# A two-layer f32 trunk: who splits the projection weights, and in which steps the stick-breaking pairs do their side work

### What is the reference?

```python
ada = silu(c) @ w_ada[i] + b_ada[i]                  # shift, scale, gate
h = rms_norm(x, g_pre[i]) * (1 + scale) + shift
u = h @ w_in[i]                                      # q, k, v and z
logits = einsum('bhqd,bhsd->bhqs', qb, k) * scale    # layer 0
log_beta = log_sigmoid(logits)
log_keep = where(strict, log_beta - logits, 0)
between = cumsum(log_keep, reverse=True) - log_keep
weights = where(strict, exp(log_beta + between), 0)
y = einsum('bhqs,bhsd->bhqd', weights, v)
y = (y * silu(z)) @ w_out[i]
x = x + gate * rms_norm(y, g_post[i])
```

### What was edited?

In the loop over the pairs, VectorE makes the weight remainders instead of GpSimd, one instruction for a kind instead of four. The splits, the packing of heads and the summing of w_ada get steps of their own from tables. The values of a pair are turned at step 4 instead of 3, after a quarter of the step's share of the projection instead of ahead of the whole. The last pair takes its tiles from the widest to the narrowest, the output projection its tokens in the same order; its weights are loaded in parts as z sets the memory free, split from step 2 on (high parts) and 5 on (remainders), and multiplied from step 9 instead of 12. The gate columns are turned inside the last pair instead of behind it.

```diff
-    outp = [OutProjection(nc, m, sb, 0)]
-    outp.append(OutProjection(nc, m, sb, 1, outp[0]))
+    outp = [OutProjection(nc, m, sb, 0, (6, 7, 4, 5, 2, 3, 0, 1))]
+    outp.append(OutProjection(nc, m, sb, 1, tuple(range(NT)), outp[0]))
...
-    def split_lo(self, pool, pair, kind):
+    def split_lo(self, engine, pair, kind):
         s = kind % 2
-        pool.wait_ge(self.hi_done, done(4 * pair + kind))
-        for k in range(0, KT, 2):
-            ks = slice(k, k + 2)
-            ins = self.nc.gpsimd.tensor_tensor(self.m["w_lo"][s][:, ks, :], self.m["w_raw"][s][:, ks, :],
-                                               self.m["w_hi"][s][:, ks, :].bitcast(F32), ALU.subtract)
-        ins.then_inc(self.lo_done, 1)
...
+        engine.wait_ge(self.hi_done, done(4 * pair + kind))
+        engine.tensor_tensor(self.m["w_lo"][s][:, :, :], self.m["w_raw"][s][:, :, :],
+                             self.m["w_hi"][s][:, :, :].bitcast(F32), ALU.subtract).then_inc(self.lo_done, 1)
...
-            if modulation and kind == 0:
-
-                k, j = divmod(n, 2 * MULS)
+            if (modulation and kind == 0) or (freed and kind == 3):
+
+                k, j = divmod(n - 2 * kind * GROUP, 2 * MULS)
...
+            elif freed and kind == 3 and half == 1 and part == MULS - 1 and k % 2:
+                mm.then_inc(freed, 1)
...
+    def tokens(self, t):
+        return slice(self.order[t] * P, self.order[t] * P + P)
...
-            if n == 0:
-                pe.wait_ge(self.weights_hi_done, KT * self.layer + KT)
+            if n < 2 * KT and i % 2 == 0:
+                pe.wait_ge(self.weights_hi_done, KT * self.layer + k + 1)
...
-    LAST = Order([(0, 0), (0, 1), (1, 0), (1, 1), (0, 2), (1, 2), (0, 3), (1, 3)])
+    LAST = Order([(0, 3), (1, 3), (0, 2), (1, 2), (0, 1), (1, 1), (0, 0), (1, 0)])
...
     LAG = 3
+    VALUES = LAG + 1
...
-    SPLITS = [1, END[1] + 2, END[3] + 2, min(END[5] + 2, TILES - 1)]
-    SPLIT_AT = [[kind for kind in range(4) if SPLITS[kind] == s] for s in range(TILES)]
-    LAST_Z = shares(2 * GROUP, [1] * 3 + [0] * (STEPS - 3))
-    LAST_Z_AT = [[half for half in range(2) if LAST_Z[s][0] < (half + 1) * GROUP <= LAST_Z[s][1]] for s in range(STEPS)]
-    HI_AT = {1: (3,), 2: (4,), 3: (5,), TILES - 4: (0,), TILES - 3: (1,), TILES - 2: (2,)}
-    LO_AT = {2: (2,), 3: (3,), TILES - 3: (0,), TILES - 2: (1,)}
-    ADA_AT = {s: k for k, s in enumerate((1, 2, 4, 6, 8, 10, 11, 13))}
-    ADA_GROUP = 5
-
-
-    OUT = shares(KT, [0] * 7 + [1] * 5 + [0] * (STEPS - 12))
-    MULTIPLY = shares(AHEAD * 2 * GROUP, [0] * 12 + [1] * (STEPS - 12))
-    AHEAD_AT = [{10: (0, 1), 14: (2,), 16: (3,), STEPS - 1: (AHEAD,)}.get(s, ()) for s in range(STEPS)]
+    W_HI_AT, W_LO_AT = {1: 0, 5: 1, 9: 2, 13: 3}, {2: 0, 6: 1, 10: 2, 14: 3}
+    HI_OWN, HI_NEXT = {0: (4, 5)}, {8: 0, 11: 1, 12: 2, 15: 3}
+    LO_OWN, LO_NEXT = {0: 2, 1: 3}, {9: 0, 12: 1}
+    ADA_AT = {s: k for k, s in enumerate((5, 7, 8, 9, 11, 12, 13, 15))}
+    ADA_GROUP = 6
+    LAST_Z = shares(2 * GROUP, [1] * 4 + [0] * (STEPS - 4))
+    LAST_Z_AT = [[0, 1] if s == 3 else [] for s in range(STEPS)]
+    LAST_ADA_AT = {s: k for k, s in enumerate(range(4, 12))}
+    LAST_ADA_GROUP = 4
+    GATES_AT = 16
+
+
+    OUT_HI_AT = {2 + k // 2: (k, k + 1) for k in range(0, KT, 2)}
+    OUT_LO_AT = {5 + k // 2: (k, k + 1) for k in range(0, KT, 2)}
+    MULTIPLY = shares(AHEAD * 2 * GROUP, [0] * 9 + [1] * (STEPS - 9))
+    AHEAD_AT = [{8: (0,), 9: (1,), 13: (2,), 16: (3,), STEPS - 1: (AHEAD,)}.get(s, ()) for s in range(STEPS)]
...
-            ada(PAIRS - 1, 0, 1, 2, 3, 4)
-
-            sp.wait_ge(proj.group_done, done(8 * PAIRS - 1))
-            outp.load_weights(sp, w_out)
-            ada(PAIRS - 1, 5, 6, 7)
+            ada(PAIRS - 1, 0)
+            outp.load_weights(sp, w_out, lambda n: (z_freed, n + 1) if n + 1 < KT // 2
+                              else (proj.group_done, done(8 * PAIRS - 1)))
+            ada(PAIRS - 1, *range(1, KT))
...
             def share(p, s, project, part):
 
+                def cut(f, l):
+                    c = f + (l - f) // (4 if s == VALUES else 2)
+                    return ((f, c), (c, l))[part]
+
...
+            def turn_gates():
+                pe.wait_ge(chain, 4)
+                pe.wait_ge(y_done, done(GROUPS * PAIRS - 3))
+                nc.tensor.transpose(O[0:DEPTH * KT, 3 * P:4 * P], m["gate_col"][:, :],
+                                    m["ident"][:, :]).then_inc(gate_turned, 1)
+
...
-                    if s != LAG:
-                        share(p, s, project, 0)
+                    share(p, s, project, 0)
+                    if s == VALUES:
+                        turn_values(p)
+                    if s == GATES_AT + 1 and not project:
+                        pe.wait_ge(gate_kept, 1)
                     for q, g in groups(p, s, first):
                         values(q, g)
-                    if s == LAG:
-                        turn_values(p)
-                        share(p, s, project, 0)
+                    if s == GATES_AT and not project:
+                        turn_gates()
+                    if s == VALUES:
                         share(p, s, project, 1)
                     for q, t in tiles(p, s, first):
                         turn(q, t)
-                    if s != LAG:
+                    if s != VALUES:
                         share(p, s, project, 1)
...
+                    if project and s in W_LO_AT:
+                        proj.split_lo(nc.vector, p + 1, W_LO_AT[s])
...
-                    for kind in SPLIT_AT[s] if project else ():
-                        proj.split_lo(pool, p + 1, kind)
```

More of the change, by code:

```diff
@@ L678, in split_hi, with multiply @@
                                   ACT.Copy).then_inc(self.hi_done, 1)
-    def split_lo(self, pool, pair, kind):
+    def split_lo(self, engine, pair, kind):
         s = kind % 2
-        pool.wait_ge(self.hi_done, done(4 * pair + kind))
-        for k in range(0, KT, 2):
-            ks = slice(k, k + 2)
-            ins = self.nc.gpsimd.tensor_tensor(self.m["w_lo"][s][:, ks, :], self.m["w_raw"][s][:, ks, :],
-                                               self.m["w_hi"][s][:, ks, :].bitcast(F32), ALU.subtract)
-        ins.then_inc(self.lo_done, 1)
-    def multiply(self, pe, pair, first, last, modulation=None):
+        engine.wait_ge(self.hi_done, done(4 * pair + kind))
+        engine.tensor_tensor(self.m["w_lo"][s][:, :, :], self.m["w_raw"][s][:, :, :],
+                             self.m["w_hi"][s][:, :, :].bitcast(F32), ALU.subtract).then_inc(self.lo_done, 1)
+    def multiply(self, pe, pair, first, last, modulation=None, freed=None):
         m, nc = self.m, self.nc
@@ L817, with __init__ @@
 class OutProjection:
-    def __init__(self, nc, m, sb, layer, before=None):
-        self.nc, self.m, self.layer = nc, m, layer
+    def __init__(self, nc, m, sb, layer, order, before=None):
+        self.nc, self.m, self.layer, self.order = nc, m, layer, order
         self.parked = [sb(f"o{layer}_parked{t}", [P, D], F32, 96 + 4 * t) for t in range(AHEAD)]
@@ L845, in __init__, with load_weights @@
         self.product, self.kept = sem("product"), sem("kept")
-    def load_weights(self, sp, w_out):
+    def tokens(self, t):
+        return slice(self.order[t] * P, self.order[t] * P + P)
+    def load_weights(self, sp, w_out, freed=None):
         for k in range(0, KT, 2):
+            if freed:
+                sp.wait_ge(*freed(k // 2))
             sp.dma_start(self.m["wo_raw"][:, k:k + 2, :], w_out[k * P:(k + 2) * P, :]
@@ L1021, in stick_breaking, with batch, value_batch, value_bank @@
     chain, gate_turned, gate_kept = sem("chain"), sem("gate_turned"), sem("gate_kept")
-    gate_rows_sb = m["o_part"]
+    z_freed = sem("z_freed")
+    gate_rows_sb = m["vectors"]
     pack = HeadPacking(nc, m, "s")
+    def batch(p, t):
+        return of(p).at[t] + (2 if t > 0 else 0)
+    def value_batch(p, b):
+        return NB * p + of(p).ch[0] + b
+    def value_bank(p, b):
+        return T[(of(p).ch[0] + b) % 2]
     def last_batch(p, t):
-        return NB * p + 2 + of(p).at[t] + of(p).ch[t] - 1
+        return NB * p + batch(p, t) + of(p).ch[t] - 1
     def last_batch_before(p, t):
         return last_batch(p, t - RA) if t >= RA else last_batch(p - 1, t - RA + TILES)
+    def ada_group(p):
+        return LAST_ADA_GROUP if of(p) is LAST else ADA_GROUP
+    def ada_columns(p):
+        return 2 * KT if of(p) is LAST else 3 * KT + HALF // P * (p - 1)
     def last_weighted_before(p, t):
@@ L1047, in ada @@
             def ada(p, *ks):
-                layer, at = (0, 2 * D + (HALF if p else 0)) if isinstance(p, int) else (1, (p - 1) * HALF)
+                layer, at = (1, (p - 1) * HALF) if not isinstance(p, int) else (0, 2 * D + (0 if p else HALF))
                 for k in ks:
@@ L1055, in pair @@
                 proj.load(sp, p + 1, 0)
-                ada(p, 0, 1, 2)
+                ada(p, 0)
                 proj.load(sp, p + 1, 1)
```

(67 more changed lines are left out.)

29 lines of the change are left out of this document (12 added, 17 removed).

### What did one profiled run look like?

One profiled execution on the slowest core, in us unless ns is written; L12 is line 12 of the kernel. 1 busy time (PEld: TensorE's weight loads), 2 busy tenths in 40 slices (PEclk: granted clock), 3 DMA queues, 4 the chain that ended last, 5 costly groups with the idle time before them and its releaser, 6 DMA issues. The chain is left out here.

```text
span 1584.1 us, 23483 instructions
## 1 busy us (share of the span) xinstructions
PE 1410.7 (89%) x7206; PEld 1159.0 (73%) x7206; DVE 1014.2 (64%) x1773; ACT 900.3 (57%) x1758; POOL 513.9 (32%) x479
## 2 busy tenths in 40 slices
PE   6889899989898998975989599999999999996898
PEld 3667777777777777764877487788878778884676
DVE  4647777778787868677628846565565656557415
ACT  4555656555565655555425547676676767666422
POOL 2025445354545344434204322222322222221214
PEclk8999999999999999996999799999999999996999
DMA  9012111112111111103014211001001000102014
GB/s 344 20 56 63 36 54 47 53 46 60 46 43 43 53 53 49 57 20 133 8 40 165 60 41 28 27 26 40 26 26 40 26 26 26 40 13 107 0 54 172
DMA packets 88590, 89.88 MB, mean 57 GB/s; under 512 B 3065, under 2 KB 68834, under 8 KB 88546
## 3 DMA queue, kind: packets, MB, share of 16 engines
q1 hardware_dynamic: 88256, 89.15, 17.7%
q10 hardware_dynamic: 290, 0.18, 0.1%
HBM read 80.92 MB, written 8.40 MB: 56 GB/s over the span
## 5 line engine op out<-in xcount | busy, mean ns | idle before, releaser
L716 PE MATMUL bank<-h_hi,w_hi 128*128 128x512 f32 x976 | 404.4, 414 | 31.8 <-POOL w_lo L685 20.8
L716 PE MATMUL bank<-h_lo,w_hi 128*128 128x512 f32 x976 | 398.8, 409 | 0.0
L716 PE MATMUL bank<-h_hi,w_lo 128*128 128x512 f32 x976 | 398.4, 408 | 0.0
L685 POOL TENSOR_TENSOR w_lo<-w_raw,w_hi 128x256 fp32r<-128x256 f32 x236 | 221.5, 968 | 313.0 <-ACT w_hi L677 313.0
L1437 POOL TENSOR_TENSOR sa<-sa,keep 128x640 f32<-128x640 f32 (+7 forms) x128 | 159.8, 1249 | 387.0 <-DVE keep L1309 387.0
L716 PEld LDWEIGHTS bank<-h_hi,w_hi 128*128 128x128 f32 x976 | 189.4, 194 | 65.9 <-issue 33.5
L1309 DVE TENSOR_TENSOR_SCAN keep<-keep 128x640 f32<-128x640 f32 (+7 forms) x128 | 206.7, 1615 | 31.1 <-ACT keep L1201 29.9
L716 PEld LDWEIGHTS bank<-h_hi,w_lo 128*128 128x128 f32 x976 | 190.2, 195 | 36.0
L716 PEld LDWEIGHTS bank<-h_lo,w_hi 128*128 128x128 f32 x976 | 189.6, 194 | 32.1
L1200 ACT ACTIVATE sa<-bank 128x512 f32<-128x512 f32 (+1 forms) x192 | 94.6, 493 | 95.2 <-PE bank L1096 57.0
L1213 ACT ACTIVATE wt_hi<-bank 128x512 fp32r<-128x512 f32 (+1 forms) x192 | 87.5, 492 | 102.0 <-PE bank L1110 99.0
(11 more groups left out here) (220 smaller groups left out, 2931.9 us busy)
## 6 DMA issues: line engine op xcount, KB each, us to landing
w_raw<-in_w_in_dram SPq DMA_DIRECT2D x63, 512.0 KB, 4.0
ada_slice<-in_w_ada_dram SPq DMA_DIRECT2D x64, 256.0 KB, 2.7
p_ada<-in_w_ada_dram SPq DMA_DIRECT2D x8, 1024.0 KB, 13.2
wo_raw<-in_w_out_dram SPq DMA_DIRECT2D x8, 1024.0 KB, 8.2
p_x<-in_x_dram SPq DMA_DIRECT2D x8, 512.0 KB, 8.0
o_x<-in_x_dram SPq DMA_DIRECT2D x8, 512.0 KB, 4.2
x_between<-o_res SPq DMA_DIRECT2D x8, 512.0 KB, 2.9
o_x<-x_between SPq DMA_DIRECT2D x8, 512.0 KB, 4.1
```

Source lines behind the costliest of these rows:

```text
L685: ins = self.nc.gpsimd.tensor_tensor(self.m["w_lo"][s][:, ks, :], self.m["w_raw"][s][:, ks, :], self.m["w_hi"][s][:, ks, :].bitcast(F32), ...
L716: mm = nc.tensor.matmul(self.bank[half][:, :], w[:, k, :], h[:, k, half * HALF:(half + 1) * HALF], start=(i == 0), stop=(i == GROUP - 1))
```

### How long did it take before?

| | |
|---|---|
| time, median of 3 | 1587.31 us (1585.12 to 1588.14) |
| profiled execution | 1585.96 us, span 1584.1 us |
| PE busy | 1410.7 us, 89% of the span |
| DVE busy | 1014.2 us, 64% |
| ACT busy | 900.3 us, 57% |
| POOL busy | 513.9 us, 32% |

### What was expected?

The prediction took TensorE to bound the kernel where the change acts. 35 us from the loop and 22 us from the last pair sum to 57 us, giving 1530 us, with 1495 to 1574 holding it 8 times in 10.

### Faster or slower?

The edit saved 3.6% of the run time.

The kernel after takes 1529.38 us (median, 1528.85 to 1529.82). The ratio to the kernel before is 0.9637 (95% interval 0.9621 to 0.9654): 57.8 us less. The total is the forecast one within a microsecond; where it comes from is not.

What follows compares the result with a forecast made beforehand.

Steps and rivals of the forecast that it cites:

- TensorE bounds the loop and has four waits in it: Loop over the pairs: TensorE is the limit, idle in four places only, 2.6, 2.1, 2.0 and 0.8 us a pair.
- the first wait goes since VectorE has room: Loop: TensorE's 2.6 us wait for GpSimd's weight remainder is removed; VectorE needs one instruction, with 6 of 20 us free.
- The way to 1615 us: Slower side, chance 0.10: VectorE's scans held behind splits waiting for ScalarE, 3 us net a pair; last pair's wide tiles 10 us.
- the waits for the remainders of the attention weights are moved, not removed: Loop: waits for VectorE's attention weight remainders only change place, since VectorE gets four more instructions a pair; no size given.
- 4 us of idle time and 1 us of clock a pair, 35 us: Loop gain: each pair saves 4 us of TensorE idle time and 1 us of lost clock, 35 us in all.
- at most 60: Loop: upper limit in us on what seven pairs hold, from about 7 us idle and up to 1.8 us clock each.
- GpSimd working less beside VectorE may give that back: Loop: less GpSimd work alongside may make up for VectorE's four more instructions a pair; no size given.
- the turned values get a quarter of the step's matmuls as cover: Loop: a quarter of a step's matmuls should hide most of the 2.0 us wait for the turned values.
- 22 us in the last pair, by the earlier load, wide tiles first and the earlier start: Last pair: these changes let the output projection's 192 matmuls fill TensorE's gaps, 22 us net of new gaps.

### Why the prediction came out right, and where its terms were wrong

**The main cause of the outcome.** The seven pairs of the loop gave 52.6 of the 57.8 us; the last pair gave 5.0. A pair went from 85.3 to 77.3 us because TensorE's idle time in it fell from 7.5 to 2.8 us and its granted clock rose from 0.96 to 1.00. This is the joint work of four parts: VectorE makes the weight remainders, and these, the head packing and the turned values stand where they hold up less of what TensorE needs next. Each is needed for the whole gain. In the kernel after, with 1529.4 us, the weight remainders given back to GpSimd make 1552.4 us; the values turned as before make 1548.3; the weight splits in their old steps 1543.5; the head packing in its old steps 1542.1. These losses (23.0, 18.9, 14.1, 12.7 us) sum to 68.7 us, more than the whole gain, so none of them is the share of its part; how they overlap was not tried. That the clock, 3.3 of the 8.0 us, rose because of the shorter waits is argued and not shown: with the packing back TensorE was idle 1.6 us longer a pair, still at 1.00.

**The step "TensorE bounds the loop and has four waits in it".** Right. All four were there in each pair (2.6, 2.1, 2.0 and 0.8 us). The first three went, the fourth stayed, and two new ones of 1.3 and 0.7 us came. Together that is 4.7 us less idle time, of the 8.0 us.

**The step "the first wait goes since VectorE has room".** Right for the change as a whole, wrong as a reason of its own. In the kernel before with only the remainders moved to VectorE, the wait of 2.6 us went, and 2.5 us of new waits for VectorE's remainders of the attention weights took its place: idle time 7.3 to 7.7 us a pair, time 1581.7 us, 3.5 to 5.5 us less. Free time on average (6 us of 20) did not decide; here the remainder must not stand ahead of the instruction that TensorE needs next. With the splits in their old steps one remainder of 1.23 us stood ahead of a wide tile's scan, and TensorE's wait for that tile's weights grew from 0.9 to 2.05 us. The way to 1615 us that I had named, VectorE held up by splits that wait for ScalarE, did not show even there: VectorE was not idle ahead of that remainder.

**The step "the waits for the remainders of the attention weights are moved, not removed".** Half wrong. The longest of them, 2.1 us ahead of the product of the w_ada sums, went. The name of the product misleads: with the w_ada sums alone back in their old steps the kernel took 1529.0 us, no loss. What TensorE waited for there comes behind a scan, and ahead of that scan VectorE had, in the kernel before, a w_ada sum and a remainder of the head packing, all beside GpSimd's pieces (start, us):

```profile
591.35 1.31 DVE L1353 SCALAR_TENSOR_TENSOR ada_acc<-ada_slice,cond_act,ada_acc 128x512 f32<-128x512 f32 x1
592.69 1.65 DVE L804 TENSOR_TENSOR q<-uq,q 64x1024 fp32r<-64x1024 f32 x1
594.36 1.91 DVE L1309 TENSOR_TENSOR_SCAN keep<-keep 128x640 f32<-128x640 f32 x1
```

With the weight remainders alone moved to VectorE the three took 0.74, 1.22 and 1.48 us, but a weight remainder of 1.22 us stood among them, and the wait was 2.1 us again. In the kernel after only a w_ada sum of 0.74 us is left ahead of the scan, and the wait is gone. With the packing alone put back beside that sum it was 0.3 us, with the weight splits alone put back 0.7 us. So no single instruction made that wait; several in one step did.

**The step "4 us of idle time and 1 us of clock a pair, 35 us".** The idle time was nearly right (4.7 us), the clock was mis-sized: 3.3 us a pair. I read a granted clock of 0.91 in one stretch of 20 us and took less than its price back; a second stretch in the same pair also fell. In the pair from 516.27 us on the clock was 0.50 from 538.9 to 542.3 and from 579.9 to 583.3 us, behind the waits of 2.0 and 2.6 us (3 us out of each, in the kernel before; busy PE, PEld, DVE, ACT, POOL; PEclk; DMA share, GB/s):

```profile
539.00:542.00 3.00, 3.00 (x10) 2.34 (x9) 2.97 (x3) 1.19 (x5) 1.57 (x1) 0.50 0.53 146
580.00:583.00 3.00, 3.00 (x10) 2.32 (x9) 2.15 (x2) 0.71 (x2) 1.90 (x2) 0.50 0.81 224
```

Each cost half of its 3.4 us. Over a whole pair the clock was 0.96 and TensorE busy 77.8 us for what takes 74.4 at 1.00. So the seven pairs held some 76 us (seven times 7.5 idle and 3.4 of clock), not at most 60. I also took a pair for 81 us; it was 85.3.

**The step "GpSimd working less beside VectorE may give that back".** Right. VectorE's busy time of a pair stayed at 64 us (64.4 before, 63.9 after) although it took over 7.0 us of remainders, since its other instructions got shorter. With the move alone they went from 64.3 to 58.9 us a pair, with the new steps to 56.9. Scans in one pair before, and the same shapes after (columns: busy, mean ns, idle before):

```profile
L1309 DVE TENSOR_TENSOR_SCAN keep<-keep 128x384 f32<-128x384 f32 x2 | 3.7, 1854 | 0.0
...
L1309 DVE TENSOR_TENSOR_SCAN keep<-keep 128x128 f32<-128x128 f32 x2 | 2.9, 1469 | 0.0
```

```profile
L1341 DVE TENSOR_TENSOR_SCAN keep<-keep 128x384 f32<-128x384 f32 x2 | 1.9, 946 | 0.0
...
L1341 DVE TENSOR_TENSOR_SCAN keep<-keep 128x128 f32<-128x128 f32 x2 | 0.8, 410 | 0.0
```

Two things lengthened scans. One of the two of 128x384 took 2.75 us, beside the multiplication by which GpSimd weighs a tile and which had begun right behind the pieces; with the pieces gone it took 0.94, and 2.75 again with them back in the new steps. The two of 128x128 took 1.41 and 1.53 us before, also beside a weighing and with no piece beside them; with the remainders alone moved they took the same, and only the new steps brought them to 0.41. The Trainium skill ("SBUF — State Buffer", section "Who interferes with whom") says that a VectorE instruction with two inputs in SBUF contends with a GpSimd instruction that reads SBUF; the trace agrees, since both inputs of a scan are in SBUF and a weighing reads it.

But this is not what the loop gained by. With only the remainders moved, VectorE's other work was 5.5 us shorter a pair and the kernel 3.5 to 5.5 us faster in all. With the remainders on GpSimd in the new steps it took 57.7 to 58.1 us a pair, 56.9 with them on VectorE, and yet 23.0 us were lost: TensorE waited for the pieces themselves, 1.3 and 2.6 us a pair.

**The step "the turned values get a quarter of the step's matmuls as cover".** Right, and worth more than its 2.0 us: with the values turned as before, a pair from the second on lost 0.8 to 1.8 us of idle time and 1.5 us of clock, the last pair 2.6 us, 18.9 us in all.

**The step "22 us in the last pair, by the earlier load, wide tiles first and the earlier start".** Wrong: 5.0 us. TensorE's idle time in it went from 33.2 to 27.5 us only. Its waits for VectorE's remainders of the attention weights, which the new order was to fill, did not shrink: 10.4 us before, 12.4 after. A wait of 5.9 us early in the pair is new, as I had expected of the wide tiles. What went is 7.6 us of waits for ScalarE ahead of scores, and 4.4 us for a remainder of the packing. The 4.6 us for the gate columns went too, but at the same place, ahead of the output projection's own stage, TensorE's sequencer now waits 4.1 us instead of 1.2 (one row of before, then two of after):

```profile
PE bank L2145 <- PEq L1038: 1.2, 1, 1.2
```

```profile
PE bank L1120 <- issue: 5.9, 1, 5.9
...
PE bank L2181 <- PEq L1065: 4.1, 1, 4.1
```

With the old order of tiles and the old start the kernel took 1531.2 us, so undoing these two costs only 1.8 us; the earlier load and the gate columns were not tried alone. Part of what stands in their way is VectorE's work, and I had named it and not counted it: with four remainders of the output weights to make, VectorE was busy 19.87 of 20 us while TensorE was busy 9.46 at a clock of 0.59. Each took 3.39 us with GpSimd making the other four beside it, against 1.2 us for one alone in the kernel before. With the remainders left out on both engines, and TensorE's work the same, the last pair fell from 127.5 to 120.9 us. That these eight remainders cost it 6.6 us is shown, well under half of the 17 us that were missing; that it is VectorE's four more than GpSimd's is read from the busy times and not tried. The new wait of 5.9 us stayed. It ends at 652.09 us, 0.1 us after VectorE's last packing instruction for the second head, which the new order needs in step 2. That this packing causes it was read from the trace and not tried.

So the total was right to a microsecond by luck: two errors cancel, the loop 18 us better than forecast, the last pair 17 us worse. The way to the gain, short waits of TensorE closed in the loop, was forecast rightly; its size was not.

### What carries over to other kernels?

Count a clock loss over the whole period of a loop, from TensorE's busy time for the same matmuls, and not from one stretch that looks low. Moving work to an engine with free time gains little if its place in that engine's order is ahead of what the critical engine waits for next; here the move alone was worth 3.5 to 5.5 us, and with the other work in its new places undoing it cost 23 us. Before counting a reordering as filled gaps, find which engine is full in the stretch where the gaps are.

### What was not expected of the hardware?

With only the remainders moved to VectorE, pairs with the same waits (7.4 and 7.3 us of idle time) took 85.6 or 82.3 us: granted 0.96 in some and 1.00 in others, 78.2 or 75.0 us busy for the same matmuls. What decided between them was not found. In one of the low ones the clock was 0.50, which is 1.2 of its 2.4 GHz, from 340.2 to 347.0 us, behind a wait of 2.1 us; in a high one the wait of 2.1 us at the same place was followed by none of this (5 us behind the wait in each; the columns are busy PE, PEld, DVE, ACT, POOL, then PEclk):

```profile
341.00:346.00 5.00, 5.00 (x24) 4.90 (x24) 0.88 (x4) 0.57 (x2) 0.00 (x0) 0.50 0.00 0
594.00:599.00 5.00, 5.00 (x36) 4.66 (x37) 2.89 (x6) 1.91 (x5) 0.00 (x0) 1.00 0.02 5
```
